# A decoder trunk on eight cores: halo values beside group 0's in one tile, angle operations behind the first scalings, a new order table

## The chip, the cores and the metric

The program runs on the 8 cores of one Trainium2 chip. Each core takes one eighth of the prompt (2048 positions) and one eighth of the samples (16 of 128, 8 positions each); the cores exchange nothing. The metric is device microseconds of the slowest core, as a median over runs. TensorE, VectorE (DVE), ScalarE (ACT) and GpSimd (POOL) each work through a row of instructions of their own; SyncE (SP) and GpSimd also issue transfers.

## The reference

One decoder layer over a prompt of 16384 positions and 128 samples of 8 positions, width 1024. What matters here:

```
h   = RMSNorm(x, g_pre_mix)
[q | k | v | u] = h @ w_in                # 512 | 128 | 128 | 512 columns
q, k = rope(q, pos), rope(k, pos)         # cos and sin of pos * theta^-j
attn = causal window attention, 128 positions, 8 heads on 2 kv heads, a sink logit for each head
pooled = per-group linear map of (trailing mean of u over 2, 4, 8, 16 positions - u)
x  += RMSNorm(concat(RMSNorm(attn), RMSNorm(pooled)) @ w_out)
x  += RMSNorm(relu(RMSNorm(x) @ w_up)^2 @ w_down)
x  += sigmoid(x @ w_ple_gate + b_ple_gate) * (pe @ w_ple)
```

A core's first position looks back 127 keys and values and 15 values of u. Those belong to the core before it, so each core recomputes them from 128 positions of x: the halo.

## The kernel before

**Tiles and groups.** A tile is 128 positions: 16 prompt tiles, one sample tile, one halo tile. Tiles are worked in six groups of 3, 3, 3, 3, 3 and 2, so that most matmuls have N = 384 columns. Channels stand on partitions, positions in the free dimension. Group 0 holds two prompt tiles and the sample tile.

**Stages of a group.** Each has a short name, and names with a group number follow below (`out2` is the output projection of group 2). `xs`, `xm`, `xr`: squares of x, their sum over channels (a matmul with ones) and its inverse root. `h`: the normed values, eight scalings on VectorE (L1223), one for each 128 channels. `q`, `k` (L646), `u` (L677), `v` (L686): projections, eight matmuls for a piece of 128 columns. `qr`, `kr`: rotation, four products out of PSUM (L1239) and two sums (L1251). `pool`: trailing sums of u. `qk`, `ex`, `mk`, `pv`: scores (L732), exponentials, masks, weighted values. `out` (L820): output projection in eight pieces of 8 matmuls; `oe` copies a piece and squares it on ScalarE, and GpSimd adds the squares (L610, tile accP); `m2` sums them on TensorE; `m3` scales the mix on VectorE (L1329) and GpSimd adds it to x (L1437). `up` (L840): 32 pieces; `re` is relu on ScalarE (L1042, tile hr, three buffers) and the square on VectorE (L1349, tile h1T); `down` (L855): 32 pieces for the eight blocks of output (four for a block); `fe`, `x3`, `gate` (L866), `tn` finish the layer.

**Halo.** `hs`, `hm`, `hx`: squares (L1189), sum (L651) and inverse root of the halo. `hh`: eight scalings of 128 columns (L1195) into a tile hH of its own. `hk`: 16 matmuls of 128 columns (L658) for its keys, `hkr` their rotation (L1201, L1205). `hv`: 32 matmuls of 16 columns (L666) for the last 16 positions of u, 8 matmuls (L670) for the values. `hve`: two copies out of PSUM (L922, L923).

**Angles.** `tv`: seven operations on VectorE (L1134 to L1146) that multiply positions with frequencies and bring the product into one period. `tbs` is the sine on ScalarE, `tbc` the shift for the cosine on VectorE (L1149 to L1155), then the cosine. `tab` spreads both into tables for each tile (L1174 to L1180).

**What sets the order.** A table `PLAN` gives each family of events (stage, group) a start and a step; all events sorted by these numbers are one list, and each engine walks it and takes its own. So a number in the table moves work on every engine. Within an engine the row is strict: an instruction that waits holds what stands behind it. Waits are on semaphores by name, as `s_hkr.at[3]` for the fourth operation of the halo's rotation.

**Weights.** Three ring slots and two slots laid over other tiles (`ring_ff` over ff, `ring_x2`) hold 1 MB pieces of weights. GpSimd first casts a piece from float32 as it loads it (L1380); SyncE writes it to a scratch tensor and later groups reload from there (L1468).

Of the kernel before, what the change touches and what calls it, by code (L numbers as in the profile page):

```python
# [1679 lines left out]
```

## Time and profile before

| what | value |
|---|---|
| median of 3 runs | 933.32 us (930.62 to 939.85) |
| profiled execution, its own time | 931.6 us |
| span of its slowest core (core 0) | 930.0 us; others 921.4 to 928.5 |
| TensorE busy | 809.8 us, 87% |
| VectorE, ScalarE, GpSimd busy | 448.5, 404.9, 395.8 us |
| TensorE's share of the chain that ended last | 70% |

The rows of the trace are from the slowest core. A row of a timeline gives the start, the length of a run of like instructions, engine and line, what is written from what, shape, count, and in brackets how long the engine was idle before it and what ended that. Matmuls overlap a little, so the length of a run is somewhat more than its share of time. The granted clock is a share of TensorE's full clock.

### The profile page before, as it was taken

The page shows a single profiled execution, that of the slowest core. Times are in us where ns is not written, and L with a number is a line of the kernel's source. Part 1 is how long each engine was busy: PE and PEld are TensorE (multiplying, and loading weights), DVE is VectorE, ACT ScalarE, POOL GpSimd, SP SyncE. Part 2 cuts the span into 40 slices and gives each one's busy share as a digit, 9 for nine tenths or more (in the row PEclk, how much of TensorE's full clock was granted, in tenths as well). Part 3 has the DMA queues.
Part 4 walks back from the last instruction along what each step waited for, and adds up shares of the span by engine and source line. Part 5 has one row for each costly group of instructions (what it writes and reads, how often), then busy time and mean ns, then how long its engine had stood idle before and what let it go on. Part 6 is the DMA issues. An engine that isn't in the chain of part 4 may idle for free.

```text
span 930.0 us, 17459 instructions; the slowest of 8 cores (921.4 to 930.0 us)
## 1 busy us (share of the span) xinstructions
PE 809.8 (87%) x5184; PEld 475.1 (51%) x5184; DVE 448.5 (48%) x900; ACT 404.9 (44%) x852; POOL 395.8 (43%) x464
## 2 busy tenths in 40 slices
PE   0855947699689999999899999879999899999984
PEld 0432522355335555655456555445665556668753
DVE  3793695378941173672444673462482334024121
ACT  3146335443444365235646245634343644224332
POOL 4044376243533665214677014682323632311355
PEclk9875875999889999999999999999999999999999
DMA  8999569889978868623586424574526485568994
GB/s 171 197 220 225 104 101 113 234 144 215 219 187 163 252 224 265 215 78 136 174 272 224 156 91 142 203 231 165 199 76 205 159 256 207 195 211 286 285 228 179
DMA packets 28330, 176.81 MB, mean 190 GB/s; under 512 B 4528, under 2 KB 5808, under 8 KB 9904
## 3 DMA queue, kind: packets, MB, share of 16 engines
q1 hardware_dynamic: 20656, 139.63, 45.2%
q0 software_dynamic: 7296, 35.98, 23.1%
q8 instruction: 47, 0.77, 0.3%
q14 instruction: 43, 0.35, 0.1%
q10 hardware_dynamic: 288, 0.08, 0.1%
HBM read 176.00 MB, written 32.90 MB: 225 GB/s over the span
## 4 chain that ended last, share of the span: by engine, by line
PE 70%; DVE 8%; DMA 6%; POOL 5%; issue 5%; ACT 4%; ACTq 0%; POOLq 0%; DVEq 0%; SPq 0%
PE ps L855 25%; PE ps L840 23%; PE ps L646 5%; PE ps L866 3%; POOL accP L610 3%; PE ps L820 3%; PE ps L620 3%; PE ps L677 3%; DMA ring<-scr_gate 2%; PE ps L732 2%; DMA xbuf<-xin 2%; DVE h1T L1349 1%; DVE mixb L1329 1%; DMA th<-pos 1%; DVE ff L1354 1%
## 5 line engine op out<-in xcount | busy, mean ns | idle before, releaser
L855 PE MATMUL ps<-h1T,ring 128*128 128x384 bf16 (+1 forms) x1536 | 250.7, 320 | 3.0 <-ACT sq L894 1.9
L840 PE MATMUL ps<-rot,ring 128*128 128x384 bf16 (+1 forms) x1440 | 226.2, 319 | 10.3 <-ACT hr L1042 10.3
L855 PEld LDWEIGHTS ps<-h1T,ring 128*128 128x128 bf16 x1536 | 148.4, 98 | 100.8 <-issue 20.1
L840 PEld LDWEIGHTS ps<-rot,ring 128*128 128x128 bf16 x1440 | 141.3, 98 | 93.7 <-issue 15.6
L1349 DVE TENSOR_TENSOR h1T<-hr 128x384 bf16<-128x384 bf16 (+1 forms) x192 | 95.3, 508 | 133.1 <-ACT hr L1042 131.7
L1042 ACT ACTIVATE hr<-ps 128x384 bf16<-128x384 f32 (+1 forms) x192 | 89.1, 471 | 111.9 <-PE ps L840 74.8
L610 POOL TENSOR_TENSOR accP<-accP,sq 128x384 f32<-128x384 f32 (+1 forms) x102 | 100.4, 984 | 57.4 <-ACT sq L894 44.4
L610 POOL TENSOR_TENSOR accB<-accB,sq 128x384 f32<-128x384 f32 (+1 forms) x42 | 40.7, 970 | 141.7 <-ACT sq L894 141.0
L866 PE MATMUL ps<-rot,ring 128*128 128x384 bf16 (+1 forms) x384 | 67.3, 317 | 4.8 <-DMA ring<-scr_gate 2.1
L1424 POOL TENSOR_SCALAR_AFFINE_SELECT PT<-PT 128x512 bf16<-128x512 bf16 x32 | 24.9, 780 | 95.8 <-ACT PT L987 58.0
L820 PE MATMUL ps<-catT,ring 128*128 128x384 bf16 (+1 forms) x352 | 60.1, 327 | 4.2 <-DVE catT L1323 1.7
L1360 DVE SCALAR_TENSOR_TENSOR th<-th,ps 128x384 f32<-128x384 f32 (+1 forms) x48 | 25.5, 532 | 76.8 <-ACT th L1072 76.8
L1437 POOL TENSOR_TENSOR xbuf<-xbuf,mixb 128x384 f32<-128x384 f32 (+1 forms) x48 | 45.4, 982 | 29.4 <-DVE mixb L1329 29.4
L610 POOL TENSOR_TENSOR accX<-accX,sq 128x384 f32<-128x384 f32 (+1 forms) x35 | 33.9, 968 | 55.4 <-ACT sq L894 52.2
L646 PE MATMUL ps<-rot,wi 128*128 128x384 bf16 (+1 forms) x288 | 52.0, 336 | 4.9 <-DVE rot L1223 4.5
L1441 POOL TENSOR_TENSOR ff<-ff,xbuf 128x384 f32<-128x384 f32 x40 | 39.3, 1014 | 34.7 <-DVE ff L1354 34.7
L1335 DVE SCALAR_TENSOR_TENSOR rot<-xbuf,gcol,RA 128x384 bf16<-128x384 f32 (+1 forms) x48 | 34.9, 795 | 38.5 <-ACT RA L886 38.5
L866 PEld LDWEIGHTS ps<-rot,ring 128*128 128x128 bf16 x384 | 36.4, 97 | 30.5 <-issue 10.2
L987 ACT ACTIVATE PT<-ps 128x512 bf16<-128x512 f32 (+1 forms) x42 | 33.6, 801 | 41.3 <-PE ps L732 34.0
L894 ACT ACTIVATE sq<-ps 128x384 f32<-128x384 f32 (+1 forms) x102 | 48.3, 474 | 6.6 <-POOL accB L610 3.5
L820 PEld LDWEIGHTS ps<-catT,ring 128*128 128x128 bf16 x352 | 34.8, 100 | 29.5 <-issue 11.4
L894 ACT ACTIVATE sq<-xbuf 128x384 f32<-128x384 f32 (+1 forms) x84 | 40.2, 499 | 13.9 <-DVE accX L610 6.7
(182 smaller groups left out, 962.7 us busy)
## 6 DMA issues: line engine op xcount, KB each, us to landing
ring<-scr_dn SPq DMA_DIRECT2D x42, 1024.0 KB, 6.1
ring<-scr_up SPq DMA_DIRECT2D x40, 1024.0 KB, 6.5
ring<-scr_gate SPq DMA_DIRECT2D x12, 1024.0 KB, 5.9
ring<-scr_out SPq DMA_DIRECT2D x9, 1024.0 KB, 5.9
y<-ff POOLq DMA_DIRECT2D x20, 384.0 KB, 5.9
xbuf<-xin SPq DMA_DIRECT2D x4, 1536.0 KB, 12.4
ring<-w_down POOLq DMA_DIRECT2D x6, 1024.0 KB, 12.8
scr_dn<-ring SPq DMA_DIRECT2D x6, 1024.0 KB, 8.6
```

What stands on the lines that cost most here:

```text
L610: e.tensor_tensor(out=a[:, 0:n], in0=a[:, 0:n], in1=sq_of(ev)[:, 0:n], op=ALU.add).then_inc(s_acc.sem, 1)
L646: last = e.matmul(ps[:, pair + ab, 0:N], lhsT=wi[:, a + ab, k, :], rhs=rot_of(g, N)[:, k, :], start=(k == 0), stop=(k == 7))
L820: last = e.matmul(ps[:, 3 + i % 4, 0:M], lhsT=buf[:, (i % 4) * 1024 + k * 128:(i % 4) * 1024 + k * 128 + 128], rhs=v8(catT, M)[:, k, :], s ...
L840: last = e.matmul(ps[:, mlp_bank((kind, g, i)), 0:M], lhsT=buf[:, k * 512 + (i % 4) * 128:k * 512 + (i % 4) * 128 + 128], rhs=rot_of(g, M) ...
L855: last = e.matmul(ps[:, bank, 0:M], lhsT=buf[:, k * 128:(k + 1) * 128], rhs=h1T[:, k, 0:M], start=(k == 0), stop=(k == 31))
L866: last = e.matmul(ps[:, mlp_bank(("gate", g, i)), 0:M], lhsT=buf[:, (i % 4) * 1024 + k * 128:(i % 4) * 1024 + k * 128 + 128], rhs=rot_of(g ...
L894: e.activation(out=sq_of(ev)[:, 0:n], in_=src, func=AF.Square).then_inc(s_sq.sem, 1)
L1042: e.activation(out=hr[n % 3][:, 0:M], in_=ps[:, mlp_bank(("up", g, i)), 0:M], func=AF.Relu).then_inc(s_relu.sem, 1)
L1335: e.scalar_tensor_tensor(out=rot_of(g, M)[:, i, :], in0=x_all(g)[:, i, :], scalar=gcol[:, 8 + i:9 + i], in1=RA[:, 0:M], op0=ALU.mult, op1= ...
L1349: e.tensor_tensor(out=h1T[:, i, 0:M], in0=h, in1=h, op=ALU.mult).then_inc(s_h1.sem, 1)
L1437: e.tensor_tensor(out=v, in0=v, in1=v8(mixb, M)[:, i, :], op=ALU.add).then_inc(s_x2.sem, 1)
L1441: e.tensor_tensor(out=v, in0=v, in1=x_all(g)[:, i, :], op=ALU.add).then_inc(s_x3.sem, 1)
```

## The change

The halo's normed values and group 0's go into one tile, `h0`, of 512 columns for each 128 channels: halo in columns 0 to 127, group 0 in 128 to 511. The tile lies over the third rot buffer and the first bytes of ff, so `ring_ff` moves up by 4096 bytes and the pooling's buffers pA, pB go over hr. The stages `hk`, `hv` and the copy of u in `hve` are gone; group 0's `k` works on all 512 columns, its `u` on the last 400, its `v` on four tiles. Pieces 2 and 3 of that `u` wait in addition for the halo's rotation, which now reads the banks of `k`. The angle operations stand behind the eighth scaling of group 0. The table `PLAN` is a new one throughout.

```
 PLAN = {
-    ("tab", 0, 0): (-24.54, 0.0), ("xm", 0, 0): (-2.98, 0.0), ("xr", 0, 0): (-124.31, 0.0), ...
+    ("tab", 0, 0): (141.7, 0.0), ("xm", 0, 0): (292.72, 0.0), ("xr", 0, 0): (-85.58, 0.0), ...
...
-    o_hb = o_ff + 8192
-    pA = at("pA", [128, 272], F32, o_hb)
-    hH = at("hH", [128, 8, 128], BF16, o_hb)
+    h0 = at("h0", [128, 8, 512], BF16, o_ff - 16 * W)
...
-    ring += [at("ring_ff", [128, 4096], BF16, o_ff), ...
+    ring += [at("ring_ff", [128, 4096], BF16, o_ff + 4096), ...
...
+    def h_of(g):
+        return h0[:, :, 128:512] if g == 0 else rot_of(g, NC[g])
...
                         for k in range(8):
                             e.wait_ge(s_h.sem, s_h.at[g, k])
-                            last = e.matmul(ps[:, pair + ab, 0:N], lhsT=wi[:, a + ab, k, :],
-                                            rhs=rot_of(g, N)[:, k, :], start=(k == 0), stop=(k == 7))
+                            if kind == "k" and g == 0:
+                                e.wait_ge(s_hh.sem, s_hh.at[k])
+                                last = e.matmul(ps[:, pair + ab, :], lhsT=wi[:, a + ab, k, :], rhs=h0[:, k, :],
+                                                start=(k == 0), stop=(k == 7))
+                            else:
+                                last = e.matmul(ps[:, pair + ab, 0:N], lhsT=wi[:, a + ab, k, :], rhs=h_of(g)[:, k, :],
+                                                start=(k == 0), stop=(k == 7))
...
-                elif kind == "hk":
...
-                elif kind == "hv":
...
                 elif kind == "u":
...
+                        if i >= 2:
+                            e.wait_ge(s_hkr.sem, s_hkr.at[3])
                     for k in range(8):
-                        last = e.matmul(ps[:, UBANK[i], 0:N], lhsT=wi[:, 6 + i, k, :], rhs=rot_of(g, N)[:, k, :],
-                                        start=(k == 0), stop=(k == 7))
+                        last = e.matmul(ps[:, UBANK[i], 0:400 if g == 0 else N], lhsT=wi[:, 6 + i, k, :],
+                                        rhs=h0[:, k, 112:512] if g == 0 else h_of(g)[:, k, :], start=(k == 0), stop=(k == 7))
...
-                    for s in range(len(GT[g])):
+                    for s in range(len(tables(g))):
...
-                elif kind == "hve":
...
                 elif kind == "ve":
...
+                    if g == 0:
+                        e.activation(out=vE[1][:, 0, :], in_=ps[:, 5, 0:128], func=AF.Copy).then_inc(s_hve.sem, 1)
...
-                if kind == "tv":
...
                 elif kind == "hkr":
-                    e.wait_ge(s_hk.sem, s_hk.last)
+                    e.wait_ge(s_qp.sem, s_qp.at["k", 0, 0])
...
+                    if (g, i) == (0, 7):
+                        e.wait_ge(d_c["pos"].sem, 16)
+                        e.wait_ge(d_c["invf"].sem, 16)
+                        e.tensor_scalar(out=A, in0=A, scalar1=invf_t[:, 0:1], scalar2=None, op0=ALU.mult).then_inc(s_tabv.sem, 1)
...
```

**VectorE, opening.** `th` are the angles, `accX` and `sq` the sum and squares of x, `sqH` those of the halo, `hH` and `xH` the halo's normed values and x. Before, from the first instruction:

```order
L1134 TENSOR_SCALAR th_102<-th_102,invf_t 128x146
...
L1144 SCALAR_TENSOR_TENSOR th_102<-th_103,th_102 128x146
L1146 TENSOR_SCALAR th_103<-th_102 128x146
L610 TENSOR_TENSOR accX<-accX,sq_90 128x384
...
L610 TENSOR_TENSOR accX<-accX,sq_92 128x384
L610 TENSOR_TENSOR accX<-accX,sq_90 128x384
L1189 TENSOR_TENSOR sqH<-sqH 128x512
L1189 TENSOR_TENSOR sqH<-sqH 128x256
L1189 TENSOR_TENSOR sqH<-sqH 128x128
L1195 SCALAR_TENSOR_TENSOR hH<-xH,gcol,RXH 128x128 x8
L1223 SCALAR_TENSOR_TENSOR rot_46<-xbuf_43,gcol,RX 128x384 x8
L1149 TENSOR_SCALAR th_103<-th_102 128x146
```

The same place of the changed program (`h_77` is the tile h0):

```order
L615 TENSOR_TENSOR accX<-accX,sq_90 128x384
L615 TENSOR_TENSOR accX<-accX,sq_88 128x384
L1166 TENSOR_TENSOR sqH<-sqH 128x512
L1166 TENSOR_TENSOR sqH<-sqH 128x256
L1166 TENSOR_TENSOR sqH<-sqH 128x128
L1200 SCALAR_TENSOR_TENSOR h_77<-xbuf_43,gcol,RX 128x384 x8
L1205 TENSOR_SCALAR th_100<-th_100,invf_t 128x146
L1207 TENSOR_SCALAR th_101<-th_100 128x146
...
L1215 SCALAR_TENSOR_TENSOR th_100<-th_101,th_100 128x146
L1217 TENSOR_SCALAR th_101<-th_100 128x146
L1172 SCALAR_TENSOR_TENSOR h_77<-xH,gcol,RXH 128x128 x8
L1126 TENSOR_SCALAR th_101<-th_100 128x146
```

The seven angle operations moved from the head to behind group 0's scalings, and the halo's scalings from ahead of group 0's to behind the angles.

**TensorE, opening.** `wi` are the input weights. Before, from the sum of x's squares to the first scores:

```order
L620 MATMUL ps<-accX,ones_f 128x384
L651 MATMUL ps<-sqH,ones_f 128x128
L646 MATMUL ps<-rot_46,wi 128x384 x32
L658 MATMUL ps<-hH,wi 128x128 x16
L666 MATMUL ps<-hH,wi 128x16 x32
L670 MATMUL ps<-wi,hH 128x128 x8
L646 MATMUL ps<-rot_46,wi 128x384 x16
L677 MATMUL ps<-rot_46,wi 128x384 x32
L686 MATMUL ps<-wi,rot_46 128x128 x24
```

The same place of the changed program:

```order
L625 MATMUL ps<-accX,ones_f 128x384
L661 MATMUL ps<-sqH,ones_f 128x128
L656 MATMUL ps<-h_77,wi 128x384 x32
L653 MATMUL ps<-h_77,wi 128x512 x16
L670 MATMUL ps<-h_77,wi 128x400 x32
L680 MATMUL ps<-wi,h_77 128x128 x32
```

The 56 halo matmuls are gone; keys, pool input and values are wider or more.

**TensorE, group 2's output.** `catT` is the normed concatenation, `h1T` the squared first layer (here group 0's), the sum over `accP` is m2. Before:

```order
L820 MATMUL ps<-catT,ring_114 128x384 x32
L855 MATMUL ps<-h1T,ring_115 128x384 x8
L820 MATMUL ps<-catT,ring_116 128x384 x8
L855 MATMUL ps<-h1T,ring_115 128x384 x8
L820 MATMUL ps<-catT,ring_116 128x384 x8
L855 MATMUL ps<-h1T,ring_115 128x384 x8
L820 MATMUL ps<-catT,ring_116 128x384 x8
L855 MATMUL ps<-h1T,ring_115 128x384 x8
L820 MATMUL ps<-catT,ring_116 128x384 x8
L855 MATMUL ps<-h1T,ring_114 128x384 x8
L620 MATMUL ps<-accP,ones_f 128x384
L855 MATMUL ps<-h1T,ring_114 128x384 x24
```

The same place of the changed program:

```order
L849 MATMUL ps<-h1T,ring_116 128x384 x32
L814 MATMUL ps<-catT,ring_114 128x384 x32
L814 MATMUL ps<-catT,ring_115 128x384 x32
L625 MATMUL ps<-accP,ones_f 128x384
L849 MATMUL ps<-h1T,ring_116 128x384 x32
L849 MATMUL ps<-h1T,ring_114 128x384 x32
L849 MATMUL ps<-h1T,ring_115 128x384 x32
```

The eight output pieces are contiguous, the sum follows them at once, and feed-forward pieces 16 to 19, which stood between output pieces, come after it.

**VectorE, group 4's first feed-forward layer.** The rows on `th` end the layer of the group before, `mixb` is the mix of group 4, `h1T` the products. Before:

```order
L1360 SCALAR_TENSOR_TENSOR th_102<-th_102,ps 128x384
L1360 SCALAR_TENSOR_TENSOR th_103<-th_103,ps 128x384
L1329 SCALAR_TENSOR_TENSOR mixb<-mixb,gcol,ps 128x384 x8
L1349 TENSOR_TENSOR h1T<-hr_106 128x384
L1349 TENSOR_TENSOR h1T<-hr_107 128x384
L1349 TENSOR_TENSOR h1T<-hr_108 128x384
L1349 TENSOR_TENSOR h1T<-hr_106 128x384
L1349 TENSOR_TENSOR h1T<-hr_107 128x384
```

The same place of the changed program:

```order
L1352 SCALAR_TENSOR_TENSOR th_100<-th_100,ps 128x384
L1352 SCALAR_TENSOR_TENSOR th_101<-th_101,ps 128x384
L1341 TENSOR_TENSOR h1T<-hr_104 128x384
L1341 TENSOR_TENSOR h1T<-hr_105 128x384
...
L1341 TENSOR_TENSOR h1T<-hr_106 128x384
L1341 TENSOR_TENSOR h1T<-hr_104 128x384
L1321 SCALAR_TENSOR_TENSOR mixb<-mixb,gcol,ps 128x384 x8
L1341 TENSOR_TENSOR h1T<-hr_105 128x384
L1341 TENSOR_TENSOR h1T<-hr_106 128x384
L1341 TENSOR_TENSOR h1T<-hr_104 128x384
```

The eight scalings of the mix moved from ahead of the first of 32 products to behind the sixteenth. In group 1 the mix moved up against its neighbours, and on GpSimd a load of w_down that stood ahead of group 1's adds to x stands behind them.

## Rows read from the trace of the kernel before

**Rows 1.** Page, parts 1 and 2: busy time; granted clock in 40 slices of the span.
```profile
PE 809.8 (87%) x5184; PEld 475.1 (51%) x5184; DVE 448.5 (48%) x900; ACT 404.9 (44%) x852; POOL 395.8 (43%) x464
...
PEclk9875875999889999999999999999999999999999
```

**Rows 2.** Timeline of TensorE, opening: start us, length us, engine, line, operation, count, [idle <-releaser].
```profile
26.02 9.13 PE L646 MATMUL ps<-rot,wi 128*128 128x384 bf16 x32 [4.36 <-DVE rot L1223]
34.98 1.06 PE L658 MATMUL ps<-hH,wi 128*128 128x128 bf16 x16
...
40.97 5.17 PE L646 MATMUL ps<-rot,wi 128*128 128x384 bf16 x16
45.97 5.36 PE L677 MATMUL ps<-rot,wi 128*128 128x384 bf16 x32
51.17 1.50 PE L686 MATMUL ps<-wi,rot 128*128 128x128 bf16 x24
52.61 0.39 PE L732 MATMUL ps<-qT,kT 32*128 32x256 bf16 x4
```

**Rows 3.** Timeline of VectorE, opening, same columns.
```profile
11.67 0.29 DVE L1134 TENSOR_SCALAR th<-th,invf_t 128x146 f32<-128x146 f32 x1 [11.67 <-DMA th<-pos]
...
23.15 2.19 DVE L1195 SCALAR_TENSOR_TENSOR hH<-xH,gcol,RXH 128x128 bf16<-128x128 f32 x8 [2.41 <-ACT RXH L919]
25.26 4.31 DVE L1223 SCALAR_TENSOR_TENSOR rot<-xbuf,gcol,RX 128x384 bf16<-128x384 f32 x8
...
35.80 0.56 DVE L1239 TENSOR_TENSOR rt<-ps,cosT 128x384 f32<-128x384 f32 x1
...
47.72 0.55 DVE L1239 TENSOR_TENSOR rt<-ps,sinT 128x384 f32<-128x384 f32 x1
...
49.52 0.28 DVE L1201 TENSOR_TENSOR sqH<-ps,cosH 128x128 f32<-128x128 f32 x1
...
50.31 0.48 DVE L1205 TENSOR_TENSOR kT<-sqH 128x128 bf16<-128x128 f32 x2
```

**Rows 4.** Line L610 on VectorE to 30 us: nanoseconds min/median/max, first and last start.
```profile
L610 DVE TENSOR_TENSOR accX<-accX,sq x7: 533/558/559, 14.3 to 18.7; 128x384 f32<-128x384 f32 x7
```

**Rows 5.** Table by stretch: busy us (count) of PE, PEld, DVE, ACT, POOL; granted clock; DMA.
```profile
40.00:46.00 6.00, 6.00 (x27) 3.39 (x27) 1.47 (x4) 0.39 (x2) 0.00 (x0) 0.51 1.03 205
```

**Rows 6.** Tile xbuf to 3 us: the two loads of x and their landing.
```profile
L599 SPq DMA_DIRECT2D xbuf<-xin x2: 398/410/421, 1.1 to 1.5; - x2
...
DMA to landing us min/median/max: 5.9/7.7/9.4
```

**Rows 7.** Timelines of VectorE and TensorE near 220 us.
```profile
220.12 8.18 DVE L1349 TENSOR_TENSOR h1T<-hr 128x384 bf16<-128x384 bf16 x3
...
228.50 4.06 PE L840 MATMUL ps<-rot,ring 128*128 128x384 bf16 x24 [1.95 <-ACT hr L1042]
```

**Rows 8.** Timeline of GpSimd, group 2's output.
```profile
294.63 0.57 POOL L1380 DMA_DIRECT2D ring<-w_down  x1 [4.13 <-PE ps L820]
...
297.37 0.99 POOL L610 TENSOR_TENSOR accP<-accP,sq 128x384 f32<-128x384 f32 x1 [0.20 <-POOL accP L610]
```

**Rows 9.** Timeline of TensorE, group 2's output.
```profile
296.35 1.46 PE L820 MATMUL ps<-catT,ring 128*128 128x384 bf16 x8 [0.97 <-DMA ring<-scr_out]
...
307.50 1.46 PE L855 MATMUL ps<-h1T,ring 128*128 128x384 bf16 x8 [1.88 <-ACT sq L894]
```

**Rows 10.** Timeline of all engines, group 4's first feed-forward layer.
```profile
613.35 7.96 PE L840 MATMUL ps<-rot,ring 128*128 128x384 bf16 x48
...
616.54 4.29 DVE L1329 SCALAR_TENSOR_TENSOR mixb<-mixb,gcol,ps 128x384 f32<-128x384 f32 x8 [1.82 <-ACT ps L886]
...
620.75 7.01 DVE L1349 TENSOR_TENSOR h1T<-hr 128x384 bf16<-128x384 bf16 x6
...
626.68 13.57 PE L840 MATMUL ps<-rot,ring 128*128 128x384 bf16 x74 [5.37 <-ACT hr L1042]
```

**Rows 11.** Page, part 6: issues of one kind, KB each, median us to landing.
```profile
ring<-w_down POOLq DMA_DIRECT2D x6, 1024.0 KB, 12.8
```

More of the change, by code:

```diff
@@ new lines @@
+    ("tab", 1, 0): (1669.38, 0.0), ("xm", 1, 0): (963.89, 0.0), ("xr", 1, 0): (1425.35, 0.0),
+    ("v", 1, 0): (2029.83, 0.0), ("ve", 1, 0): (1941.99, 0.0), ("k", 1, 0): (1875.35, 0.0),
+    ("kr", 1, 0): (1783.75, 0.0), ("cmP", 1, 0): (2223.44, 0.0), ("cpr", 1, 0): (2066.6, 0.0),
+    ("cmA", 1, 0): (2244.97, 0.0), ("car", 1, 0): (2133.63, 0.0), ("m2", 1, 0): (2702.88, 0.0),
[3 rows of a table added]
+    ("pool", 1, 0): (1854.26, 0.03), ("pmm", 1, 0): (2200.55, 0.97), ("pe", 1, 0): (2013.87, 1.51),
[4 rows of a table added]
+    ("gate", 1, 0): (4957.58, 0.33), ("gate", 1, 1): (4965.2, 3.43), ("tn", 1, 0): (4668.76, 0.62),
[5 rows of a table added]
@@ new lines @@
+    ("down", 1, 1): (4293.17, 3.36), ("down", 1, 2): (4317.51, 5.73), ("down", 1, 3): (4362.95, 0.16),
+    ("tab", 2, 0): (2702.84, 0.0), ("xm", 2, 0): (2361.55, 0.0), ("xr", 2, 0): (2447.57, 0.0),
+    ("v", 2, 0): (2851.77, 0.0), ("ve", 2, 0): (2841.76, 0.0), ("k", 2, 0): (2737.66, 0.0),
+    ("kr", 2, 0): (2810.48, 0.0), ("cmP", 2, 0): (3226.78, 0.0), ("cpr", 2, 0): (3094.24, 0.0),
+    ("cmA", 2, 0): (3456.54, 0.0), ("car", 2, 0): (3434.03, 0.0), ("m2", 2, 0): (3489.86, 0.0),
[3 rows of a table added]
+    ("pool", 2, 0): (2815.99, 4.83), ("pmm", 2, 0): (3153.85, 0.24), ("pe", 2, 0): (2944.12, 2.57),
[4 rows of a table added]
@@ new lines @@
+    ("pool", 3, 0): (4171.38, 1.13), ("pmm", 3, 0): (4302.57, 6.03), ("pe", 3, 0): (4298.75, 2.43),
[4 rows of a table added]
+    ("gate", 3, 0): (7481.43, 3.6), ("gate", 3, 1): (7583.1, 0.08), ("tn", 3, 0): (6856.09, 1.39),
[5 rows of a table added]
+    ("down", 3, 1): (6403.16, 7.24), ("down", 3, 2): (6487.04, 5.89), ("down", 3, 3): (6694.79, 0.82),
+    ("tab", 4, 0): (4935.04, 0.0), ("xm", 4, 0): (5084.67, 0.0), ("xr", 4, 0): (5080.46, 0.0),
+    ("v", 4, 0): (5186.45, 0.0), ("ve", 4, 0): (5197.9, 0.0), ("k", 4, 0): (5157.32, 0.0),
+    ("kr", 4, 0): (5192.14, 0.0), ("cmP", 4, 0): (5284.6, 0.0), ("cpr", 4, 0): (5256.82, 0.0),
@@ L193 @@
+    ("kr", 5, 0): (6194.65, 0.0), ("cmP", 5, 0): (6579.82, 0.0), ("cpr", 5, 0): (6536.65, 0.0),
+    ("cmA", 5, 0): (6761.12, 0.0), ("car", 5, 0): (6668.26, 0.0), ("m2", 5, 0): (7645.47, 0.0),
[3 rows of a table added]
+    ("pool", 5, 0): (6329.83, 1.27), ("pmm", 5, 0): (6484.36, 3.35), ("pe", 5, 0): (6452.82, 0.11),
[4 rows of a table added]
+    ("gate", 5, 0): (9143.81, 3.8), ("gate", 5, 1): (9287.78, 0.0), ("tn", 5, 0): (9016.34, 0.15),
[5 rows of a table added]
+    ("down", 5, 1): (8202.48, 0.02), ("down", 5, 2): (8231.25, 0.4), ("down", 5, 3): (8310.37, 1.08),
 }
@@ L407, in x_all, with hcol @@
         return v8(xbuf[g % NX], NC[g])
+    def h_of(g):
+        return h0[:, :, 128:512] if g == 0 else rot_of(g, NC[g])
+    def hcol(g):
+        return 128 if g == 0 else 0
     def rot_of(g, n):
@@ L951, in _ @@
                         e.wait_ge(s_pool.sem, s_pool.at[g - 1, i, npool(g - 1, i) - 1])
[L952 removed]
+                    lo = 16 if g else 0
+                    e.activation(out=ubuf[:, i, lo:16 + w], in_=ps[:, UBANK[i], 0:16 + w - lo],
+                                 func=AF.Copy).then_inc(s_uev.sem, 1)
                     if w < N:
@@ L1227, in _ @@
                     n = N
+                    lo = hcol(g) if kind == "kr" else 0
                     pair = 5 if ev[0::2] == ("qr", 1) else 3
```

160 lines of the change are left out of this document (55 added, 105 removed), and 144 rows, old and new, of the table PLAN.

## The prediction

> **What bounds the kernel now.** I read the page first, then TensorE's timeline, then those of the engines that it waits for. In [rows 1] TensorE is busy for 809.8 of 930.0 us, and its granted clock is below full in the first third alone. So a change of order pays where TensorE idles or stands at half clock, and nowhere else: in the opening, up to the first scores; in the attention of groups 0 to 2; and at single gaps later.
>
> In the opening TensorE starts the first queries at 26.02 and the first scores at 52.61 [rows 2]. The queries wait for VectorE's normed values of group 0, which start at 25.26, behind the eight scalings of the halo (23.15) [rows 3]. Both need sums of squares, whose seven adds start at 14.3 [rows 4], when the seven angle operations that begin at 11.67 are through [rows 3]. Later, halo matmuls hold TensorE from 34.98 to 40.97; then the keys run at 5.17 us for 16, 0.323 each, and the pool input just behind takes 5.36 for 32, 0.168 each [rows 2]. The granted clock of 40 to 46 us is 0.51 [rows 5]: the keys stand at the lower level (1.2 GHz), the pool input at the upper one (2.4 GHz).
>
> **The change, part by part.** The sum is made against the profiled execution, 931.6 us (its span is 930.0); the median of the runs is 933.32, 1.7 above.
>
> *Opening, up to the queries.* Seven angle operations leave the front of VectorE's row: from 11.67 to 14.3, 2.6 us. More is not to be had than the second half of x allows: it is issued at 1.5 and lands 9.4 later, at 10.9 [rows 6]. The last four squares cannot be added before some 11.5 (0.6 for a square, by the adds' length of 0.56). Seven adds start from 14.3 to 18.7, 0.73 apart [rows 4], so four end near 14.3 instead of 19.2: 4.9 earlier. From there to the first scaling of group 0 are 6.0 us in before (25.26), and 2.2 of them are the halo's scalings [rows 3], which now stand behind. 14.3 and 3.8 give 18; I take 17.7, since no halo sum stands between the two steps of the norm any more. Group 0's scalings take 4.31, to 22.0, and the angle operations 2.6, to 24.6.
>
> *Opening, up to the keys.* The sine on ScalarE I take as hidden under the halo's scalings (2.2, to 26.8); what it needs beyond them is added. From the end of group 0's scalings at 29.57 to the first rotation product at 35.80 are 6.2 us of cosine and tables [rows 3]; with 0.2 for the sine's edge the rotation starts at 33.2. It gains only 2.6 of the 4.9, because the angles moved into its path and the halo's scalings with them. Its first four products free the banks that the keys write: in before four such products follow the keys' end (46.14, [rows 2]) and the fourth ends at 48.27 [rows 3], 2.1. I take 1.9 without the handover, which gives 35.1. The keys started at 40.97 in before, so 5.9 us of halo matmuls (34.98 to 40.97) are gone from ahead of them.
>
> *Keys, pool input, values.* The keys are now 16 matmuls of 512 columns. Queries that start 0.8 us behind the scalings, at 18.5, end by their 9.13 us near 27.6 [rows 2], so TensorE idles some 7.5 us before the keys. At the keys' pitch of before, 0.323 for 384 columns, 512 take 0.43 and 16 of them 6.9; by the pool input's 0.168 they take 0.22 and 3.6. I take 6.5, nearer to the row of the same place: they end at 41.6. Pieces 2 and 3 of the pool input now wait for the halo's rotation (49.52 to 50.79, 1.3) and for the keys' four products (1.9) behind it [rows 3], so until 44.8. The first two pieces, 16 matmuls of 400 columns at 0.175, cover that until 44.4. The others end at 47.6. Values are 32 matmuls in place of 24, whose 1.44 us (51.17 to 52.61) make 0.06 each [rows 2]: 2.0. The scores start at 49.6: **minus 3.0**. With the keys at the upper level it is minus 6.0. With keys, pool input and values all at the lower one, they start near 57.2: plus 4.6.
>
> *Group 1.* In before three products of VectorE take 8.18 us while GpSimd adds to x, and TensorE idles 1.95 at 228.50 [rows 7]. The new order brings the mix of group 1 forward and takes a weight load off GpSimd's row ahead of those adds, so that adds and products meet less. Minus 2, bounds minus 2 and nothing.
>
> *Group 2.* Output pieces 4 to 7 were woven with the second feed-forward layer; now they follow pieces 0 to 3, and the sum over their squares comes at once. It needs GpSimd's eight adds of squares. In before GpSimd gets past a weight load at 294.63, released by the end of output piece 3; one other add follows, and the first of these eight starts one pitch of 1.20 before the row at 297.37, at 296.2 [rows 8]. Without gaps the eight end at 305.6. TensorE does four pieces in 5.2 us (32 matmuls of 0.163, as the 8 in 1.46 less their overlap), from 294.5 to 299.7: it idles some 5.9. In before this stretch idles 0.97 and 1.88 [rows 9]: plus 3.1. After an idle of 5.37 us at 626.68, 74 matmuls take 13.57 us [rows 10], 0.183 each, which is 1.5 us above 0.163 each. One more sum, that of the attention, moves to where its adds are barely done, about 0.5. Together **plus 5**; bounds nothing (if the adds keep up with the pieces) and plus 10 (a long stretch at half clock behind it).
>
> *Group 4.* Eight scalings of the mix stand ahead of VectorE's first product h1T (616.54, 4.29), and the products then crawl (six in 7.01); TensorE does six pieces (48 matmuls from 613.35) and idles 5.37 until 626.68, 10.1 us after the scalings began, then loses 1.5 to the clock [rows 10]. Now the scalings stand behind product 15. TensorE has the same six pieces there, 7.8 us, of which 0.9 are used up when product 15 is done. If the products crawl as before, 10.1 less 6.9 leaves an idle of 3.2; if they get in between the adds, none. **Minus 4**, bounds minus 6.9 and nothing.
>
> A rule speaks against this term. The Trainium skill, SBUF — State Buffer, section Who interferes with whom, says that a VectorE instruction with two SBUF inputs and a GpSimd instruction that reads SBUF contend for a shared pair of ports, and the one that starts first has it for the whole instruction. The crawl in [rows 7, 10] fits it. By the rule a new place alone frees nothing, since as many adds meet as many products; the term would be nothing instead of minus 4.
>
> *The rest.* ScalarE's two halo copies go, sums of group 0's attention come a step earlier, and reloads on SP's queue and GpSimd's casts start when their slots come free. What moves there lies under TensorE's work in the groups behind, which is near full clock [rows 1]; without that cover it costs its own length. Minus 1, bounds minus 3 and plus 3.
>
> Sum: minus 3, minus 2, plus 5, minus 4, minus 1, together **minus 5**. 931.6 becomes 926.6 for a profiled run, and the median 933.32 becomes 928.3.
>
> **The rivals.** *A fast opening:* the keys run at the upper level (minus 6.0) and group 4 gives all 6.9; the sum is minus 10.9, 922.4. For it: in before the keys fell to 0.51 behind halo matmuls of few columns, and these are gone. Against it: 7.5 us of idle ahead.
>
> *The clock in the opening, the other side:* keys, pool input and values stay at the lower level; the opening costs 4.6 instead of giving 3.0, net plus 2.6, 935.9. It turns the sign when the scores start later than 54.6. For it: the idle ahead, and a wait between the pieces. Against it: in before the pool input ran at 0.168 straight behind keys at 0.323 [rows 2].
>
> *The ports:* group 4 gives nothing, minus 1 in all, 932.3.
>
> *A weight load in group 2:* one cast now starts as feed-forward piece 15 ends, and piece 16 waits for it. It has 10.4 us of output pieces, 5.9 of idle and 0.7 of sum, 17.0 in all; such a load lands 12.8 after its issue [rows 11]. From 17.0 on each us counts; at 25 it is plus 8, 936.3.
>
> **How the numbers follow.** Forecast 928.3: 0.45, its own range 924 to 932. Fast opening 0.25, clock 0.12, ports 0.12, load 0.06. A measurement of this kernel can tell about 1% from no change: below 924.0 is faster, above 942.6 slower. Faster is the fast case and 0.03 of the forecast's edge, 0.28. Slower needs the clock or the load case with the rest at plus 3 and group 2 at its upper bound, 0.08 of their 0.18. Within 1% remain 0.64. The range goes from 918, the fast case with the rest at minus 3 or so, to 938, the clock and load cases; outside are about 2 in 10.
>
> **What would show it.** The scores start at 49 to 50 us, the keys take 0.43 each and the pool input 0.17. In group 2 an idle of 5 to 6 us stands before the sum that follows output piece 7, with matmuls of 0.32 behind it. In group 4 no idle of 5 us, in group 1 none of 1.95. The prediction is wrong if the scores start later than 52.6, if the gap of group 2 is under 2 us, or if TensorE has a wait of several us where no row of before has one.

## The result, and the profile after

The changed kernel takes 921.05 us (median of 4 executions, 919.58 to 922.57) beside 932.67 us for the kernel before (4 executions): a ratio of 0.9883, 95% interval 0.9862 to 0.9904. That is 11.6 us less, where the prediction said 5. The time lies in its range; the forecast "within 1%" does not hold, since the gain is 1.2%. Executions in which the cores of a die ran slower are left out throughout; five experiments had one execution left, have no ratio, and are read by their marks.

A **mark** below is the start of a stage's first matmul, or the end of a layer's last one, as the median over the eight cores of one profiled execution. (The layer in which group 4's mix stands, called group 4's in [rows 10], is group 3's first layer, as group 1's mix stands in group 0's.) The stretches between them show where the 10.6 us between the two profiled executions came from. Six of the experiments leave the program of before as it is in the first five rows of the table. Their stretches there differ from those of before by up to 0.5, 1.6, 0.8, 0.4 and 0.9 us, row by row, and their marks by up to 2.3. So the -1.5 in the table says nothing, and the -1.4 little:

| stretch | before, us | after, us | change | predicted |
|---|---|---|---|---|
| start to first scores | 52.6 | 50.0 | -2.6 | -3.0 |
| first scores to group 1's output | 136.8 | 135.3 | -1.5 | in the rest |
| from there to the end of group 0's first layer, with group 1's mix in it | 49.6 | 48.2 | -1.4 | -2 |
| from there to group 2's output (group 2's scores) | 47.4 | 41.3 | -6.1 | in the rest |
| group 2's output to the end of group 0's second layer | 35.2 | 40.6 | +5.4 | +5 |
| from there to group 3's first layer | 289.1 | 290.3 | +1.2 | in the rest |
| group 3's first layer, with group 4's mix in it | 49.5 | 41.8 | -7.7 | -4 |
| from there to the end | 266.2 | 268.3 | +2.1 | in the rest |

The page of the changed kernel, parts 1 and 2, answers to [rows 1]:

```profile
PE 803.4 (87%) x5136; PEld 470.9 (51%) x5136; DVE 439.3 (48%) x900; ACT 407.7 (44%) x851; POOL 395.8 (43%) x464
...
PEclk9875886999989999999999999999999999999997
```

Only 6.4 us of TensorE's busy time are gone; the rest of the gain is idle time. (The page is that of the slowest core, now core 7.) All timelines below have the columns of [rows 2]. TensorE's of the opening (core 0, the core of [rows 2]):

```profile
18.69 9.42 PE L656 MATMUL ps<-h,wi 128*128 128x384 bf16 x32 [1.23 <-DVE h L1200]
35.85 5.21 PE L653 MATMUL ps<-h,wi 128*128 128x512 bf16 x16 [7.74 <-DVE qT L1245]
40.90 2.87 PE L670 MATMUL ps<-h,wi 128*128 128x400 bf16 x16
44.75 2.87 PE L670 MATMUL ps<-h,wi 128*128 128x400 bf16 x16 [0.98 <-DVE rt L1233]
47.45 1.95 PE L680 MATMUL ps<-wi,h 128*128 128x128 bf16 x32
49.33 0.39 PE L726 MATMUL ps<-qT,kT 32*128 32x256 bf16 x4
```

VectorE's, of the same place, answers to [rows 3], and the table by stretch to [rows 5]:

```profile
17.92 4.32 DVE L1200 SCALAR_TENSOR_TENSOR h<-xbuf,gcol,RX 128x384 bf16<-128x384 f32 x8 [1.38 <-ACT RX L880]
...
33.44 0.56 DVE L1233 TENSOR_TENSOR rt<-ps,cosT 128x384 f32<-128x384 f32 x1
...
41.24 0.29 DVE L1178 TENSOR_TENSOR sqH<-ps,cosH 128x128 f32<-128x128 f32 x1 [2.12 <-PE ps L653]
```

```profile
34.00:40.00 6.00, 4.15 (x12) 1.61 (x13) 5.12 (x11) 0.00 (x0) 0.00 (x0) 0.57 0.99 216
40.00:46.00 6.00, 5.02 (x29) 2.64 (x28) 4.76 (x16) 1.26 (x4) 0.00 (x0) 1.00 1.05 199
```

Queries start 7.3 us earlier, but the scores 3.3 on this core: 7.74 of idle stand ahead of the keys. The granted clock of 34 to 40 us is 0.57; that of 40 to 46 us is 1.00, where it was 0.51.

Group 2's output, TensorE and then GpSimd, answers to [rows 8, 9]:

```profile
272.98 10.56 PE L814 MATMUL ps<-catT,ring 128*128 128x384 bf16 x64
288.82 1.62 PE L625 MATMUL ps<-accP,ones_f 128*128 128x384 f32 x2 [5.27 <-POOL accP L615]
290.23 6.10 PE L849 MATMUL ps<-h1T,ring 128*128 128x384 bf16 x32
```

```profile
278.89 0.53 POOL L1372 DMA_DIRECT2D ring<-w_down  x1 [4.58 <-PE ps L814]
...
280.39 0.99 POOL L615 TENSOR_TENSOR accP<-accP,sq 128x384 f32<-128x384 f32 x1
...
287.58 0.99 POOL L615 TENSOR_TENSOR accP<-accP,sq 128x384 f32<-128x384 f32 x1 [0.20 <-POOL accP L615]
```

The sum waits 5.27 for seven adds of squares, which stand with one other add behind the issue of a weight load on GpSimd's row. Its own two matmuls take 1.62 instead of 0.81, at half clock (the granted clock of 289 to 291 us is 0.50), and the next 32 take 0.19 each instead of 0.16.

Group 3's first layer with group 4's mix in it, TensorE, GpSimd and VectorE, answers to [rows 10]:

```profile
602.98 41.76 PE L834 MATMUL ps<-rot,ring 128*128 128x384 bf16 x256
```

```profile
624.96 4.29 DVE L1321 SCALAR_TENSOR_TENSOR mixb<-mixb,gcol,ps 128x384 f32<-128x384 f32 x8
625.72 8.15 POOL L1429 TENSOR_TENSOR xbuf<-xbuf,mixb 128x384 f32<-128x384 f32 x8 [17.99 <-DVE mixb L1321]
629.16 5.46 DVE L1341 TENSOR_TENSOR h1T<-hr 128x384 bf16<-128x384 bf16 x7
```

All 256 matmuls run without a gap, where one of 5.37 stood in [rows 10], and seven products take 5.46 beside GpSimd's adds, where six took 7.01.

Last, group 2's scores, of which the prediction had no term. TensorE before:

```profile
243.41 1.22 PE L620 MATMUL ps<-accP,ones_f 128*128 128x384 f32 x2 [3.02 <-POOL accP L610]
...
253.38 1.62 PE L620 MATMUL ps<-accP,ones_f 128*128 128x384 f32 x2 [1.76 <-POOL accP L610]
254.79 2.77 PE L855 MATMUL ps<-h1T,ring 128*128 128x384 bf16 x8
```

And after:

```profile
231.69 0.81 PE L625 MATMUL ps<-accP,ones_f 128*128 128x384 f32 x2
...
238.07 0.91 PE L625 MATMUL ps<-accP,ones_f 128*128 128x384 f32 x2
238.82 1.46 PE L849 MATMUL ps<-h1T,ring 128*128 128x384 bf16 x8
```

Both sums waited for GpSimd's adds, and the eight matmuls behind the second ran at half clock (2.77 us for 1.46; the granted clock of 255 to 257 us is 0.50). Neither wait is left.

### The profile page after: what moved, and what is told of

It is laid out like the page before. It is cut to its first block, busy times and chain, and to the rows that moved or that the text cites. A ratio compares the mean times of both kernels' runs of the same rounds, so it can differ in the third digit from the quotient of the medians.

```text
span 919.6 us, 17323 instructions; the slowest of 8 cores (912.1 to 919.6 us)
## 1 busy us (share of the span) xinstructions
PE 803.4 (87%) x5136; PEld 470.9 (51%) x5136; DVE 439.3 (48%) x900; ACT 407.7 (44%) x851; POOL 395.8 (43%) x464
## 4 chain that ended last, share of the span: by engine, by line
PE 74%; DVE 7%; DMA 5%; issue 5%; ACT 4%; POOL 4%; DVEq 0%; POOLq 0%; ACTq 0%; SPq 0%
PE ps L849 25%; PE ps L834 24%; PE ps L814 5%; PE ps L656 3%; PE ps L860 3%; PE ps L670 3%; PE ps L625 3%; POOL accP L615 2%; DMA ring<-scr_gate 2%; PE ps L726 2%; DMA xH<-xin 2%; PE ps L753 1%; DMA ring<-scr_dn 1%; PE ps L776 1%; DVE rt L1233 1%
## 5 line engine op out<-in xcount | busy, mean ns | idle before, releaser
L849 PE MATMUL ps<-h1T,ring 128*128 128x384 bf16 (+1 forms) x1536 | 247.7, 320 | 1.0 <-DMA ring<-scr_dn 1.0
L1341 DVE TENSOR_TENSOR h1T<-hr 128x384 bf16<-128x384 bf16 (+1 forms) x192 | 84.4, 452 | 161.5 <-ACT hr L1035 160.8
L1429 POOL TENSOR_TENSOR xbuf<-xbuf,mixb 128x384 f32<-128x384 f32 (+1 forms) x48 | 46.6, 1004 | 47.4 <-DVE mixb L1321 47.4
L860 PEld LDWEIGHTS ps<-rot,ring 128*128 128x128 bf16 x384 | 37.6, 100 | 33.2 <-issue 12.8
L615 POOL TENSOR_TENSOR accX<-accX,sq 128x384 f32<-128x384 f32 (+1 forms) x35 | 33.2, 949 | 36.5 <-ACT sq L888 34.0
L1283 DVE TENSOR_TENSOR dsum<-ps,esk 128x512 f32<-128x512 f32 x17 | 11.7, 691 | 71.0 <-PE ps L753 57.8
L1065 ACT ACTIVATE th<-ps,bh 128x384 f32<-128x384 f32 (+1 forms) x48 | 26.6, 562 | 40.9 <-PE ps L860 25.2
L1439 POOL TENSOR_TENSOR ff<-ff,th 128x384 f32<-128x384 f32 x40 | 39.4, 999 | 10.9 <-DVE th L1352 10.6
```

Of the source, the lines that this page charges most:

```text
L615: e.tensor_tensor(out=a[:, 0:n], in0=a[:, 0:n], in1=sq_of(ev)[:, 0:n], op=ALU.add).then_inc(s_acc.sem, 1)
L849: last = e.matmul(ps[:, bank, 0:M], lhsT=buf[:, k * 128:(k + 1) * 128], rhs=h1T[:, k, 0:M], start=(k == 0), stop=(k == 31))
L860: last = e.matmul(ps[:, mlp_bank(("gate", g, i)), 0:M], lhsT=buf[:, (i % 4) * 1024 + k * 128:(i % 4) * 1024 + k * 128 + 128], rhs=rot_of(g ...
L1341: e.tensor_tensor(out=h1T[:, i, 0:M], in0=h, in1=h, op=ALU.mult).then_inc(s_h1.sem, 1)
L1429: e.tensor_tensor(out=v, in0=v, in1=v8(mixb, M)[:, i, :], op=ALU.add).then_inc(s_x2.sem, 1)
L1439: e.tensor_tensor(out=v, in0=v, in1=t, op=ALU.add).then_inc(s_y.sem, 1)
```

## The experiments

In the diffs, `ORDER` is the sorted list of events, `PLAN_B` the table of before, `PLAN_A` that of the changed kernel, and `other` sorts the events by a table as `order` does.

**The opening alone, and the rest alone.** The first is the changed kernel with before's order from the first scores on, the second the kernel before with the new order from there on.

```diff
+OLD = other(PLAN_B)
+HEAD = ORDER[:ORDER.index(("qk", 0, 0))]
+ORDER = HEAD + [e for e in OLD if e not in HEAD]
```

> The opening of the changed kernel alone: code and tile of the change, its order up to the first scores, and from there the order of the kernel before. Theory of three places (opening 2.6, scores of group 2 some 6, mix of group 4 7.7, less 5.4 for the early sum of group 2): the scores start near 50.0 us on the median core and the time is 932.7 less 2.6, 930.1 (929 to 931.5). Rival, the opening's gain is absorbed by later waits: 932 to 933. Rival, the opening carries most of the gain: below 926.

```diff
+NEW = other({**{k: PLAN[k] for k in PLAN}, **PLAN_A})
+HEAD = ORDER[:ORDER.index(("qk", 0, 0))]
+ORDER = HEAD + [e for e in NEW if e not in HEAD]
```

> The opposite half: the code of the kernel before with its own opening (halo matmuls apart, angle operations first), and from the first scores on the order of the changed kernel. Theory of three places: 921.05 plus 2.6, 923.7 (922 to 925), with the mix of group 4 and the scores of group 2 as in the changed kernel. Rival, the opening is absorbed: 921. Rival, the opening carries the gain: above 928.

The opening alone: 933.73 us, ratio 0.9998 (0.9982 to 1.0014). Its scores start 2.0 earlier; at group 0's output 0.7 of that is left, and at the end mark nothing (+1.4). The rest alone: 924.42 us, 0.9901 (0.9875 to 0.9928), with 6.2 in group 2's scores and 7.7 in group 3's first layer. So most of the gain is the order's. At the end mark the changed kernel is 2.4 us ahead of the rest alone (10.6 less 8.2), but the intervals of the two ratios overlap: that the opening pays with the new order behind it is not shown.

**Group 2's scores put back** in the changed kernel:

```diff
+OLD = other(PLAN_B)
+HEAD = ORDER[:ORDER.index(("up", 0, 16))]
+MID = [e for e in OLD[:OLD.index(("out", 2, 0))] if e not in HEAD]
+ORDER = HEAD + MID + [e for e in ORDER if e not in HEAD and e not in MID]
```

> The changed kernel with one stretch put back: from piece 16 of group 0's first feed-forward layer up to the first output piece of group 2, all engines follow the order of the kernel before; ahead and behind, the order of the changed kernel. Theory: this stretch carries 6 us (scores and sums of group 2 that no longer wait for GpSimd's adds, and no half clock behind such waits): 921.05 plus 5 to 6, 926 to 927. Rival (the stretch only moves idle that comes back at the early sum of group 2): 921 to 922.5.

928.2 us, beside four executions of before on the same chip from 929.6 to 930.8. Group 2's output starts 5.1 before that of the kernel before instead of 11.6, and 6.5 are missing at the end too (4.1 for 10.6). So this stretch is worth 6.5 us by the marks of one execution; the time is a little above the 926 to 927 expected.

**Group 1's mix alone**, in the kernel before:

```diff
+MOVED = [e for e in ORDER if e[:2] in (("m3", 1), ("m4", 1))]
+ORDER = [e for e in ORDER if e not in MOVED]
+N = ORDER.index(("re", 0, 16))
+ORDER = ORDER[:N] + MOVED[:8] + ORDER[N:]
+for j, r in enumerate((21, 22, 23, 24, 25, 25, 26, 27)):
+    ORDER.insert(ORDER.index(("re", 0, r) if j != 5 else ("m4", 1, 4)) + 1, ("m4", 1, j))
```

> Of the change only group 1: before's code and order, with the eight scalings of group 1's mix moved ahead of the ReLU of piece 16 (from behind that of piece 17), and the eight squares of its new x from between the ReLUs of pieces 25 to 29 up to those of pieces 21 to 27. Theory: the two waits of group 2's scores (3.02 at 243.41 and 1.76 at 253.38, with half clock behind) start from this late mix, whose squares GpSimd adds until 243.1. Moved alone, the first wait is gone and most of what follows it: the end of group 0's first feed-forward layer comes 0 to 2 us earlier, group 2's output projection 5 to 8 us earlier, the time is 926 to 929. Rival: the second wait and the half clock come from the place of the pool's squares and of the scores themselves, which stay; then only the first wait goes, the output projection comes 2 to 4 us earlier, the time is 929 to 932. Third: the first sum waits for something else behind GpSimd's adds (weight loads on its row, squares of ScalarE's that stand late), and under 2 us are gained.

930.17 us, 0.9962 (0.9943 to 0.9981); group 2's output starts 3.8 earlier. That is the rival of the expectation. TensorE, group 2's scores:

```profile
240.48 0.81 PE L627 MATMUL ps<-accP,ones_f 128*128 128x384 f32 x2
...
249.39 0.48 PE L805 MATMUL ps<-rT,pw 128*128 128x384 bf16 x1 [4.62 <-DVE ubuf L1286]
...
252.12 1.62 PE L627 MATMUL ps<-accP,ones_f 128*128 128x384 f32 x2 [1.71 <-POOL accP L617]
253.53 2.77 PE L862 MATMUL ps<-h1T,ring 128*128 128x384 bf16 x8
```

The first sum waits no more, and the second layer starts 5.3 earlier. Then TensorE waits 4.62 for VectorE's pooling, the second sum 1.71, and half clock follows as before: 1.5 of the 5.3 are lost again. By difference, what is left of this stretch's gain belongs to the earlier place of group 2's pooling and scores; that move was not tried by itself, so this is not shown.

**Group 4's mix alone**, in the kernel before, and then with the squares of group 5's x behind later ReLUs, as in the changed kernel:

```diff
+MIX = [e for e in ORDER if e[:2] == ("m3", 4)]
+ORDER = [e for e in ORDER if e not in MIX]
+N = ORDER.index(("re", 3, 15)) + 1
+ORDER = ORDER[:N] + MIX + ORDER[N:]
```

> The kernel before with one thing moved: the eight scalings of group 4's mix (and GpSimd's adds of it) from ahead of the first of 32 products to behind the sixteenth. Theory: the idle of 5.4 us of TensorE and the half clock behind it go, minus 7 to minus 7.7, 925.0 to 925.7, and the products behind the mix take 0.8 each. Rival, the ports: as many adds meet as many products, one product is held for 5 us in the new place too, TensorE idles 2 to 5 us there, 929 to 932.

```diff
+SQ = [e for e in ORDER if e[:2] == ("xs", 5)]
...
+for j, e in enumerate(SQ):
+    ORDER.insert(ORDER.index(("re", 3, 21 + j)) + 1, e)
```

> The kernel before with two things moved: the mix of group 4 behind the sixteenth product, as in the run with that alone, and the eight squares of group 5's x on ScalarE from behind product 15 to behind products 21 to 28, where the changed kernel has them. Theory (the squares need GpSimd, which is at the mix, and hold ScalarE's relu behind them): now no idle of TensorE remains in this layer, and the time is 7 to 7.7 below before, 925 to 926. Rival (the gain of the changed kernel in this layer has another source): as with the mix alone, 1 to 2 below before, 931 to 932.

The mix alone: 933.19 us, 0.9985 (0.9963 to 1.0006), 1.7 us gained in the layer. Neither the theory (925) nor the rival (a held product) came. All engines, there:

```profile
632.64 8.03 POOL L1442 TENSOR_TENSOR xbuf<-xbuf,mixb 128x384 f32<-128x384 f32 x8 [18.00 <-DVE mixb L1334]
...
636.08 2.79 DVE L1354 TENSOR_TENSOR h1T<-hr 128x384 bf16<-128x384 bf16 x3
...
641.45 0.42 ACT L899 ACTIVATE sq<-xbuf 128x256 f32<-128x256 f32 x1 [6.04 <-POOL accX L615]
...
642.50 7.67 PE L845 MATMUL ps<-rot,ring 128*128 128x384 bf16 x37 [3.84 <-ACT hr L1047]
```

The products are no longer held (2.79 for three), yet TensorE idles 3.84: ScalarE stands 6.04 at a square of group 5, whose buffer comes free only by a GpSimd add behind the eight of the mix, and the next ReLU stands behind that square. With the squares moved too: 925.48 us, 0.9944 (0.9918 to 0.9971), 6.8 in the layer, of which 1.6 are lost again ahead of the next one.

**The early sum in group 2 put later**, and **the old weave put back**, both in the changed kernel:

```diff
+ORDER.remove(("m2", 2, 0))
+ORDER.insert(ORDER.index(("down", 0, 19)) + 1, ("m2", 2, 0))
```

> The changed kernel with one matmul pair moved: the sum over group 2's output squares comes behind feed-forward pieces 16 to 19 instead of ahead of them. Theory: the idle of 5.3 us ahead of the sum goes under 5.2 us of matmuls; the load for piece 16 has 10.4 us instead of 16 and lands some 1 to 3 us late; net minus 2 to minus 4, 917 to 919. Rival: the load lands so late that the idle stays as long, 921.

```diff
+OLD = other(PLAN_B)
+HEAD = ORDER[:ORDER.index(("out", 2, 0))]
+MID = [e for e in OLD[:OLD.index(("down", 0, 31)) + 1] if e not in HEAD]
+ORDER = HEAD + MID + [e for e in ORDER if e not in HEAD and e not in MID]
```

> The changed kernel with one stretch put back: from the first output piece of group 2 to the last piece of group 0's second feed-forward layer, all engines follow the order of the kernel before (output pieces 4 to 7 woven with pieces 16 to 19, the sum behind piece 20). Theory (the early sum costs 5.4 us in this stretch and nothing else there differs): 921.05 less 5.4, 915.7 (914.5 to 917), 2 below the run with the sum alone moved, since the load for piece 16 starts earlier too. Rival (the gain of the scores ahead is idle that comes back here whatever the order): 918 to 921.

The later sum: 917.81 us (915.84 to 920.73), 0.9837 (0.9805 to 0.9869), the lowest median of all. TensorE, group 2's output:

```profile
285.87 5.36 PE L852 MATMUL ps<-h1T,ring 128*128 128x384 bf16 x32 [1.36 <-DMA ring<-w_down]
291.07 0.81 PE L628 MATMUL ps<-accP,ones_f 128*128 128x384 f32 x2
295.25 5.36 PE L852 MATMUL ps<-h1T,ring 128*128 128x384 bf16 x32 [3.37 <-DMA ring<-w_down]
```

The 5.27 are gone; in their place TensorE waits 1.36 and 3.37 for weight loads, and some 3 us of gain are left over. The old weave: 920.28 us, 0.9887 (0.9843 to 0.9931), the same as the changed kernel, where the theory wanted 5 us less. The stretch from group 2's output to the end of the second layer is still 3.4 us longer than in before (2.8 with the later sum, 5.4 in the changed kernel). TensorE of its slowest core:

```profile
285.76 2.72 PE L987 MATMUL ps<-h1T,ring 128*128 128x384 bf16 x8 [3.62 <-DMA ring<-w_down]
```

A second-layer piece that stands early between the output pieces is there before its weights; the wait is 0.7 to 4.1 us on the eight cores. The contiguous output pieces had given that load its time, so the weave is no free alternative.

**What holds a product: GpSimd's adds made to wait.** The kernel before, where a number for group 3 and one for group 4 say which scaling of the mix GpSimd's first adds to x wait for; `e7_lag_b` has `{3: 2, 4: 4}` and `e11_lag_c` has `{3: 6, 4: 5}` in place of the `{3: 1, 4: 2}` shown.

```diff
-                    e.wait_ge(s_mx.sem, s_mx.at[g, i])
+                    e.wait_ge(s_mx.sem, s_mx.at[g, max(i, {3: 1, 4: 2}.get(g, 0))])
```

> The kernel before with GpSimd's first add of the mix held back: in group 3 until the second scaling (adds start 1.3 instead of 0.76 us behind the first scaling), in group 4 until the third (1.8 instead of 1.55). The first product starts 4.2 behind the first scaling in both. Theory of the moment (a product is held by all the adds that are queued if it starts at the edge of an add, as at 0.22 and 0.74 us into one, and gets its turn in the middle, as at 0.38 to 0.57): group 3's product comes at the edge and is now held some 6 us, group 4's comes 0.46 us into an add and gets in between (1.1 each), so the 5 us product there goes. Rival, the order (adds that start late hold the product, adds that start early let it in): both are held. Rival, the ports go to GpSimd whatever the moment: both are held.

> As the run before this one, with other numbers: in group 3 GpSimd's first add waits for the third scaling (1.8 us behind the first), in group 4 for the fifth (2.9). The first product then starts some 0.46 us into an add in group 3 and 0.35 in group 4. Theory of the moment: neither is held for more than 1.2 us, and group 4's idle of 5.4 us is gone. Rival, late adds hold the product: both are held, 6 us in group 3 and over 6 in group 4.

> The kernel before with GpSimd's first add of the mix held back further: in group 3 until the seventh scaling, in group 4 until the sixth. Adds then start 3.95 and 3.4 us behind the first scaling, and the first product comes 0.25 and 0.8 us into an add. So far products at 0.22 and 0.74 were held and those at 0.04, 0.37, 0.46 and 0.57 were not. If the moment within the add decides, both are held, group 3's for some 7 us with an idle of TensorE of 2 to 4. If something else of group 1 and of the unchanged group 4 decides (a load ahead of the adds on GpSimd's row), neither is held.

924.16, 924.17 and 924.17 us, beside executions of before on the same chips from 929.6 to 933.9: all three gain 6.2 to 7.3 us at the end mark, nearly all in group 3's first layer (6.6 to 7.0). VectorE's products met the adds at different moments (0.04, 0.29 and 0.82 us into an add among them), and none was held; without the added wait products were held that came 0.22 and 0.74 us into an add. So the theory that the moment decides falls. GpSimd, VectorE and TensorE of the first of the three:

```profile
612.95 8.27 POOL L1437 TENSOR_TENSOR xbuf<-xbuf,mixb 128x384 f32<-128x384 f32 x8 [0.28 <-DVE mixb L1329]
615.34 7.14 DVE L1349 TENSOR_TENSOR h1T<-hr 128x384 bf16<-128x384 bf16 x9
616.81 13.48 PE L840 MATMUL ps<-rot,ring 128*128 128x384 bf16 x82 [0.91 <-ACT hr L1042]
```

**The adds made not to wait.** In the kernel before the issue of a load moves to between the wait and the first add of group 3; in group 4 a small memset stands between such an issue and the adds.

```diff
+                    if (g, i) == (3, 0):
+                        load_pe(2)
...
-                        load_pe(g + 1)
+                        if g != 1:
+                            load_pe(g + 1)
+                    if (g, i) == (2, 7):
+                        e.memset(dum[:], 0.0)
```

> The kernel before with GpSimd's row changed just ahead of two mixes, to find what makes adds hold a product. In group 3 the issue of one transfer (peT) now stands between the wait for the first scaling and the first add, so the adds follow an issue without a wait; they start some 1.3 us behind the first scaling. In group 4 a short write (a memset of 64 columns) stands between that issue and the adds, which still follow without a wait. The moment within an add is out as a cause by the run before. If adds hold the product whenever they follow other work without a wait: held in both, some 6 us in group 3, 5 in group 4. If it takes the issue of a transfer straight ahead: held in group 3 alone, and group 4's idle of 5.4 us goes. If neither: held in none or in group 4 alone.

940.93 us, 6.3 behind before at the end mark. Now one of group 3's products is held too, for 5.41 us, and one of group 4's still (5.30); group 2's first layer, in which group 3's mix stands, takes 6.3 us longer. GpSimd, VectorE and TensorE of that place:

```profile
478.40 0.54 POOL L1367 DMA_DIRECT2D peT<-pein  x1 [3.94 <-DVE mixb L1330]
478.96 7.66 POOL L1440 TENSOR_TENSOR xbuf<-xbuf,mixb 128x384 f32<-128x384 f32 x8
481.42 7.22 DVE L1350 TENSOR_TENSOR h1T<-hr 128x384 bf16<-128x384 bf16 x6
487.56 12.67 PE L841 MATMUL ps<-rot,ring 128*128 128x384 bf16 x68 [3.56 <-ACT hr L1043]
```

In before the adds of groups 1 and 4 follow other work in the same way:

```profile
219.35 0.53 POOL L1380 DMA_DIRECT2D ring<-w_down  x1 [12.26 <-DVE mixb L1329]
219.90 7.65 POOL L1437 TENSOR_TENSOR xbuf<-xbuf,mixb 128x384 f32<-128x384 f32 x8
...
617.53 0.55 POOL L1366 DMA_DIRECT2D peT<-pein  x1
618.09 7.64 POOL L1437 TENSOR_TENSOR xbuf<-xbuf,mixb 128x384 f32<-128x384 f32 x8
```

## Why the prediction was right in part and its size wrong

**Right: the opening** (-2.6 for -3.0). First scaling 17.92 for 17.7, first rotation 33.44 for 33.2, keys 35.85 for 35.1, scores 49.33 for 49.6. On this core half of the keys ran at 0.43 each and the rest at 0.22, so they took 5.21, not 6.5 (5.0 to 6.6 on the eight cores). The halo's rotation starts at 41.24, as the keys end; the keys' four products follow it, and the last two pieces of the pool input start behind them at 44.75, as forecast (44.8). This path runs through the end of the keys. So the half of them at the lower level is most of what kept the "fast opening" from its minus 6.0: by these pitches it cost some 1.7 us, an estimate, of the 2.7 between 49.33 and the 46.6 that minus 6.0 means. The prediction did not ask whether the attention behind can use an earlier start; with the old order it cannot, as the first experiment shows.

**Right in its number, and partly by luck: group 2's early sum** (+5.4 for +5). The idle is 5.27 for 5.9, and the matmuls behind it are slowed as said. But I had counted eight adds of squares where there are seven, in before too (the first square is written into the sum); seven end at 304.4 in my sum and leave an idle of 4.7. And the plus is not the early sum's alone: with the sum later or the old weave back, 2.8 and 3.4 of it remain, in waits for weight loads. The rival of the weight load was hidden by that idle, and showed with 3.37 us as soon as the idle was gone.

**Group 1** (-1.4 for -2): an idle stays where 1.95 stood in [rows 7]. ScalarE and TensorE of the changed kernel:

```profile
227.16 0.49 ACT L1035 ACTIVATE hr<-ps 128x384 bf16<-128x384 f32 x1 [3.43 <-DVE h1T L1341]
...
227.80 4.06 PE L834 MATMUL ps<-rot,ring_ff 128*128 128x384 bf16 x24 [1.63 <-ACT hr L1035]
```

No add to x runs there any more; the ReLU ahead of it waited 3.43 for a product that stood behind group 2's pooling on VectorE. But the move is worth more behind the layer: alone it takes the wait of 3.02 away and brings group 2's output 3.8 forward. The prediction followed the adds to x to the products beside them, and not to the sum that comes out of them.

**Wrong in size: group 4**, "minus 4, bounds minus 6.9 and nothing". It measured -7.7 (on core 0, from whose rows the bound was worked out, -6.9: the whole idle and the whole loss to the clock). I put it between products that crawl and products that get in, with the rule on the ports for the lower end. The row that decides was on GpSimd's side, which I had not weighed: in before the eight adds start at 618.09 with no idle ahead of them, in the changed kernel at 625.72 out of an idle of 17.99. In every run where they start from a wait, products get in. By the Trainium skill, SBUF — State Buffer, section Who interferes with whom, whichever issues first has the shared ports for the whole of an instruction. Here the same order, adds first, had VectorE's product held through the whole rest of a run of adds, or through one add at most, and the measurement decides. The ports' rival (nothing in group 4) fails with that. The term also rested on a second move that I had not counted: without that of group 5's squares the new place gives 1.7.

**Wrong: "The rest. Minus 1, bounds minus 3 and plus 3".** It measured -4.3 (-1.5, -6.1, +1.2, +2.1 in the table), of which the -6.1 is the part that is well clear of what executions differ by. Its cover, "under TensorE's work in the groups behind, which is near full clock", does not hold in group 2's scores: [rows 1] show a granted clock below full there, and TensorE waited 3.02 and 1.76 for sums over GpSimd's late adds. I had named the attention of groups 0 to 2 as a place where a change of order pays, and then priced group 2's output alone.

By the marks group 4 gave 3.7 more than said and the rest 3.3 more; the opening, group 1 and group 2 came out 0.4, 0.6 and 0.4 worse: -10.6 for -5. The fast opening's 922.4 is the nearest to the time, and that is luck: all of group 4's gain came, its opening did not, and the scores of group 2, which it did not name, made up for it.

**The clock's rival** did not come: 40 to 46 us stand at 1.00. The version with the later sum takes the good moves and leaves the one that costs: 917.81 us.

## What to carry to other kernels

When a table reorders everything, go through every place where the engine that bounds waits, and ask of each which row its releaser starts from; a stretch left in "the rest" can be the largest term. A wait removed on one engine can bring out the next one behind it: group 4's mix paid only with the squares moved too, and group 1's mix alone met the wait for the pooling. Before pricing two engines that get in each other's way, look at both timelines: length of the run of the one, idle ahead of it, length of the other's instructions.
